# Weaving the third attention into its projections, with two more expert tiles resident and the norm sums reordered

### What does this kernel compute?

```python
def moba_attention(x, w_q, w_o, kb, vb, k_mean):   # 8 heads of 128; 256 tokens are one block: causal attention
    q = rotary((x @ w_q).reshape(B, S, H, dh), ...) * (dh ** -0.5)
    ...
    p = jax.nn.softmax(s_own, axis=-1)
    return (p @ v_own) @ w_o

def hier_moe(x, w_rg, b_rg, w_re, b_re, w_gate, w_up, w_down):   # 4 groups x 4 experts, one group, 2 experts a token
    ...
    for g in range(G):
        hg = jax.nn.silu(jnp.einsum('td,edf->tef', t, w_gate[g])) * jnp.einsum('td,edf->tef', t, w_up[g])
        y = y + jnp.einsum('tef,efd->td', hg * combine[:, g, :, None], w_down[g])

def second_block(x, ...):
    h = x
    h = h + retention(rms_norm(h, ret_norm[0]), ...)
    h = h + hier_moe(rms_norm(h, ffn_norm[0]), ...)
    kb, vb, k_mean = shared_kv(h, kv_norm, w_kv)
    h = h + moba_attention(rms_norm(h, attn_norm[0]), w_q[0], w_o[0], kb, vb, k_mean)
    h = h + hier_moe(rms_norm(h, ffn_norm[1]), ...)
    return rms_norm(h, final_norm)
```

### Which lines change?

Four things are done at once.

1. The third attention is woven: values of the second half, later queries and the first half (chunks 0 to 3) of the output projection are put between the steps of the eight heads, and the output projection is done in two halves with a residual addition for each. The score buffers move into the arena.
2. Two more places for expert tiles are made, in memory that is otherwise idle there. Gate tiles alternate between the slots (0, 3) and (6, 7), so those of a pair are asked for one pair earlier; from pair 7 on gates use (6, 7) alone.
3. For the norms at the start of the second attention and of retention each square is made right behind its chunk's x_high, and the product with ones stands one block of columns later; VectorE applies the norm of retention's queries and keys one block later.
4. The last output block of the second attention does all its second half behind the other three, and each residual comes ahead of the next weight split; the mask of the biases is added only at the two edges it touches, in eight pieces of another shape.

```diff
--- before.py
+++ after.py
...
+
+    HEADS2 = 8
+    FILL2 = {0: ("mv", 1, 0), 1: ("mv", 1, 1), 2: ("mq", 2), 4: ("mq", 3), 8: ("woa", 0), 9: ("woa", 1)}
+    ROT2 = {0: 1, 3: 2, 5: 3}
+    SPLIT2 = {5: (0,), 6: (1,), 7: (2, 3), 8: (4,), 9: (5,), 10: (6,)}
...
+    with nc.sbuf_tensor("ahead_a", [P, TILE], F32) as ahead_a:
+        pass
...
+    def expert_slot(s):
+
+        return {6: ahead_a[:, :], 7: ahead_b}[s] if s >= SLOTS else ring[:, s, :]
+
...
@@ -903,6 +962,10 @@
                                  A["w_dense"][bass.ds(i * 4 + (first + j), 1), :, :].rearrange("a p n -> p (a n)")
                                  ).then_inc(w_full[mlp_slots[name][j]], 16)
 
+        def gate_slots(p):
...
                 sp.wait_ge(*(tile_free(held[s]) if s < DENSE_SLOTS else (psum_full, read[segment_end[l] - 1])))
 
-            def load_pair(wait, row):
-
-                for w in range(3):
-                    for x in range(2):
-                        s = 3 * x + w
-                        wait(s)
-                        sp.dma_start(ring[:, s, :],
-                                     A["w_expert"][l, bass.ds(row(x) + w, 1), :, :].rearrange("a p n -> p (a n)")
-                                     ).then_inc(moe_w[l][s], 16)
-
+            def load_tile(s, row):
+
+                sp.dma_start(expert_slot(s), A["w_expert"][l, row, :, :]).then_inc(moe_w[l][s], 16)
 
             for w in range(3):
                 for x in range(2):
                     take_slot(3 * x + w)
-                    sp.dma_start(ring[:, 3 * x + w, :], A["w_expert"][l, 3 * x + w, :, :]).then_inc(
-                        moe_w[l][3 * x + w], 16)
-
-            def taken(p):
-                return lambda s: sp.wait_ge(moe[l]["pe"], p * 6 + pe_read[s % 3])
-
-            with sp.Fori(1, EXPERTS // 2 - 1) as p:
-                load_pair(taken(p), lambda x: p * 6 + 3 * x)
+                    load_tile(3 * x + w, 3 * x + w)
+            for x in range(2):
+                take_slot(6 + x)
+                load_tile(6 + x, 6 + 3 * x)
+            for p in range(1, EXPERTS // 2 - 1):
+                if p < EXPERTS // 2 - 2:
+                    sp.wait_ge(moe[l]["pe"], p * 6 + pe_read[0])
+                    for x in range(2):
+                        load_tile(gate_slots(p + 1)[x], 6 * (p + 1) + 3 * x)
+                for w in (1, 2):
+                    sp.wait_ge(moe[l]["pe"], p * 6 + pe_read[w])
+                    for x in range(2):
+                        load_tile(3 * x + w, 6 * p + 3 * x + w)
             sp.wait_ge(route_ready, l + 1)
             sp.wait_ge(item_ready, l + 1)
             pairs = sp.value_load(pairs_i[0:1, 0:1], min_val=EXPERTS // 2, max_val=PAIRS)
             with sp.Fori(EXPERTS // 2 - 1, pairs) as p:
                 e = [sp.value_load(expert_i[0:1, bass.ds(p * 2 + (x - EXPERTS + 2), 1)], min_val=0, max_val=EXPERTS - 1)
                      for x in range(2)]
-                load_pair(taken(p), lambda x: e[x] * 3)
+                for w in range(3):
+                    sp.wait_ge(moe[l]["pe"], p * 6 + pe_read[w])
+                    for x in range(2):
+                        s = 6 + x if w == 0 else 3 * x + w
+                        sp.dma_start(expert_slot(s),
+                                     A["w_expert"][l, bass.ds(e[x] * 3 + w, 1), :, :].rearrange("a p n -> p (a n)")
+                                     ).then_inc(moe_w[l][s], 16)
             return pairs
 
...
-        for j in range(8):
-            pool.tensor_tensor(bias_c[:, 2 * j:2 * j + 2, :], bias_c[:, 2 * j:2 * j + 2, :],
-                               const("maskt").unsqueeze(1).to_broadcast([P, 2, TW]), ALU.add).then_inc(bias_masked, 1)
+        for j in range(4):
+            for a in (META, META + REAL):
+                edge = bias_c[:, 4 * j:4 * j + 4, a:a + P]
+                pool.tensor_tensor(edge, edge, const("maskt")[:, a:a + P].unsqueeze(1).to_broadcast([P, 4, P]),
+                                   ALU.add).then_inc(bias_masked, 1)
...
-        def sums(i):
+        def sums(i, parts=(0,), whole=True):
 
             c0, T, _, _ = NORMS[i]
             o = take(("norm", i))
-            for x in range(2 if i == 5 else 1):
+            for x in parts:
...
-            mm.then_inc(sum_full, 1)
+            if whole:
+                mm.then_inc(sum_full, 1)
...
         columns(("kc", 0), xh, xl, T0, "norm2")
+        columns(("vc", 0), xh, xl, T0)
         sums(2)
-        columns(("vc", 0), xh, xl, T0)
...
             if s == N1 + 2:
-                for n in range(2, 4):
-                    half_product1(("out1", n), (4, 5), True, False)
+                half_product1(("out1", 2), (4, 5), True, False)
             if pv1(s) is not None:
                 values1(pv1(s))
-        for n in range(4):
+        for n in range(3):
             half_product1(("out1", n), (6,), False, False)
-        for n in range(4):
+        for n in range(3):
             half_product1(("out1", n), (7,), False, True)
+        half_product1(("out1", 3), (4, 5, 6, 7), True, True)
         mlp(1)
 
         for n in range(8):
             columns(("ret_qk", n), xhr, xlr, REAL, "norm5" if n == 0 else None)
             if n == 1:
-                sums(5)
+                sums(5, (0,), False)
+            if n == 2:
+                sums(5, (1,))
         for j in range(4):
             take(("ret_v", j))
             b0, c0 = uses["ret_v", j]["banks"][0], uses["ret_v", j]["quarter"]
...
             pairs = pe.value_load(pairs_i[0:1, 0:1], min_val=EXPERTS // 2, max_val=PAIRS)
-            with pe.Fori(0, pairs) as p:
+
+            def pair(p, gates, gate_loads):
+
                 pe.wait_ge(M["xe_act"], p + 1)
                 pe.wait_ge(M["xe_dve"], p + 1)
+                for s in gates:
+                    pe.wait_ge(moe_w[l][s], gate_loads)
...
-                    for x in range(2):
-                        pe.wait_ge(moe_w[l][3 * x + g], p * 16 + 16)
+                    if g == 1:
+                        for x in range(2):
+                            pe.wait_ge(moe_w[l][3 * x + 1], p * 16 + 16)
+                    w = [slot(s) for s in (gates if g == 0 else (1, 4))]
                     for k in range(KC):
...
                 mm.then_inc(M["pe"], 1)
+
+            with pe.Fori(0, EXPERTS // 4 - 1) as i:
+                pair(i * 2, (0, 3), i * 16 + 16)
+                pair(i * 2 + 1, (6, 7), i * 16 + 16)
+            pair(EXPERTS // 2 - 2, (0, 3), EXPERTS // 4 * 16)
+            with pe.Fori(EXPERTS // 2 - 1, pairs) as p:
+                pair(p, (6, 7), p * 16 - 48)
...
-        got(("mv", 1, 1))
-        for h in range(8 + 3):
-            if h < 8:
-                o = take(("mscore", h))
-                pe.matmul(o[:, 0:P], mq[:, h, 0:P], mk[:, h, 0:P], start=True, stop=True)
-                pe.matmul(o[:, P:384], mq[:, h, P:REAL], mk[:, h, :], start=True, stop=True).then_inc(psum_full, 1)
-            if 2 <= h < 10:
-                g = h - 2
+
+        def values2(j, tt):
+            rows(("mv", j, tt), weights(("kv", 2 + j)), 0, 512, xn, META + tt * P, META + (tt + 1) * P)
+
+        def half_product2(key, chunks):
+
+            o = take(key)
+            c0 = uses[key]["quarter"]
+            pe.wait_ge(wl_ready, c0 + 1)
+            for k in chunks:
+                pe.wait_ge(xl_ready, split_base["moba"] + k + 1)
+                for c in range(2):
+                    w = slice(2 * P * (k % 4) + P * c, 2 * P * (k % 4) + P * c + P)
+                    out_ = o[:, c * REAL:(c + 1) * REAL]
+                    pe.matmul(out_, wl[:, c0 % 4, w], xhr[:, k, :], start=(k == chunks[0] and c == 0), stop=False,
+                              skip_group_check=True)
+                    pe.matmul(out_, wh[:, c0 % 4, w], xlr[:, k, :], start=False, stop=False, skip_group_check=True)
+                    mm = pe.matmul(out_, wh[:, c0 % 4, w], xhr[:, k, :], start=False, stop=(k == chunks[-1]),
+                                   skip_group_check=True)
+            mm.then_inc(psum_full, 1)
+
+        for tt in range(2):
+            values2(0, tt)
+        columns(("mq", 0), xhr, xlr, REAL, "xq")
+        columns(("mq", 1), xhr, xlr, REAL)
+        turned("mq", 0, mtmp[:, 0, :])
+        for s in range(HEADS2 + 3):
+            if s < HEADS2:
+                pe.wait_ge(rope_done, 6 + 4 + s // 2 + 1)
+                o = take(("mscore", s))
+                pe.matmul(o[:, 0:P], mq[:, s, 0:P], mk[:, s, 0:P], start=True, stop=True)
+                pe.matmul(o[:, P:384], mq[:, s, P:REAL], mk[:, s, :], start=True, stop=True).then_inc(psum_full, 1)
+            if s in ROT2:
+                turned("mq", ROT2[s], mtmp[:, ROT2[s] % 2, :])
+            if s in FILL2:
+                key = FILL2[s]
+                if key[0] == "mv":
+                    values2(*key[1:])
+                elif key[0] == "mq":
+                    columns(key, xhr, xlr, REAL)
+                else:
+                    half_product2(key, range(4))
```

(195 more changed lines are left out.)

93 lines of the change are left out of this document (35 added, 58 removed).

### What does the profiler show before the change?

One profiled execution on the slowest core, in us unless ns is written; L12 is line 12 of the kernel. 1 busy time (PEld: TensorE's weight loads), 2 busy tenths in 40 slices (PEclk: granted clock), 3 DMA queues, 4 the chain that ended last, 5 costly groups with the idle time before them and its releaser, 6 DMA issues.

```text
span 1636.1 us, 25272 instructions
## 1 busy us (share of the span) xinstructions
PE 1514.5 (93%) x9938; PEld 1164.3 (71%) x9938; DVE 817.0 (50%) x1435; ACT 594.7 (36%) x1032; POOL 181.2 (11%) x171
## 2 busy tenths in 40 slices
PE   7998899998989999889989899999898989999997
PEld 6775899997679999888989754544657864444544
DVE  6867666676766666685566421111545441111213
ACT  4565544434654444534444211111424421111111
POOL 1000522253004332300000000000200000000000
PEclk9998999998999999989999899999999989999998
DMA  9041655444134545434511699999624169999993
GB/s 395 4 155 52 222 183 194 155 155 155 53 136 155 203 165 199 155 127 183 205 53 59 256 418 429 428 429 428 273 103 155 52 260 425 429 428 428 428 429 122
DMA packets 28753, 379.66 MB, mean 232 GB/s; under 512 B 3446, under 2 KB 4854, under 8 KB 5760
## 3 DMA queue, kind: packets, MB, share of 16 engines
q1 hardware_dynamic: 27312, 373.92, 57.3%
q0 software_dynamic: 928, 4.30, 0.7%
q10 hardware_dynamic: 432, 0.32, 0.1%
HBM read 377.45 MB, written 1.09 MB: 231 GB/s over the span
## 4 chain that ended last, share of the span: by engine, by line
PE 67%; DMA 16%; DVE 9%; ACT 3%; POOL 2%; issue 2%; SPq 0%; DVEq 0%; ACTq 0%; POOLq 0%
DMA ring<-w_expert_dram 15%; PE psum L1535 13%; PE psum L1071 13%; PE psum L1073 12%; PE psum L1072 12%; PE psum L1528 2%; PE psum L1093 2%; DVE weight_low L2101 2%; PE psum L1517 1%; POOL xn L1019 1%; PE psum L1428 1%; PE psum L1426 1%; PE psum L1427 1%; PE psum L1358 1%; PE psum L1348 1%
## 5 line engine op out<-in xcount | busy, mean ns | idle before, releaser
L1071 PE MATMUL psum<-x_high,weight_low 128*128 128x256 f32 (+1 forms) x1248 | 371.0, 297 | 32.9 <-DVE weight_low L2101 12.7
L1072 PE MATMUL psum<-x_low,weight_high 128*128 128x256 f32 (+1 forms) x1248 | 361.5, 290 | 0.0
L1073 PE MATMUL psum<-x_high,weight_high 128*128 128x256 f32 (+1 forms) x1248 | 361.5, 290 | 0.0
L2101 DVE TENSOR_TENSOR weight_low<-ring,weight_high 128x1024 fp32r<-128x1024 f32 x196 | 257.5, 1323 | 124.9 <-ACT weight_high L1682 124.4
L1535 PE MATMUL psum<-ring,xn 128*64 128x512 f32 x1152 | 263.2, 612 | 20.2 <-DMA ring<-w_expert_dram 19.8
L1071 PEld LDWEIGHTS psum<-x_high,weight_low 128*128 128x128 f32 x1248 | 242.8, 195 | 49.2 <-issue 21.7
L1682 ACT ACTIVATE weight_high<-ring 128x1024 fp32r<-128x1024 f32 x196 | 205.2, 1053 | 152.2 <-PE psum L1073 126.3
L1072 PEld LDWEIGHTS psum<-x_low,weight_high 128*128 128x128 f32 x1248 | 242.5, 194 | 1.7 <-issue 1.2
L1073 PEld LDWEIGHTS psum<-x_high,weight_high 128*128 128x128 f32 x1248 | 243.2, 195 | 0.0
L1535 PEld LDWEIGHTS psum<-ring,xn 128*64 128x64 f32 x1152 | 91.6, 141 | 188.1 <-issue 188.1
L1071 PE MATMUL psum<-hidden_high,weight_low 128*128 128x272 f32 (+1 forms) x512 | 147.2, 287 | 2.8 <-DVE hidden_low L2323 2.8
(11 more groups left out here) (339 smaller groups left out, 2114.3 us busy)
## 6 DMA issues: line engine op xcount, KB each, us to landing
ring<-w_expert_dram SPq DMA_DIRECT2D x108, 2048.0 KB, 16.0
ring<-w_dense_dram SPq DMA_DIRECT2D x68, 2048.0 KB, 8.2
arena<-scratch_dram POOLq DMA_DIRECT2D x1, 3328.0 KB, 12.8
constants_sb<-constants_dram SPq DMA_DIRECT2D x1, 1287.5 KB, 7.8
hT<-x_dram SPq DMA_DIRECT2D x1, 1088.0 KB, 5.2
constants_sb<-constants_dram SPq DMA_DIRECT2D x1, 1056.0 KB, 15.9
out_dram<-xn SPq DMA_DIRECT2D x8, 128.0 KB, 1.8
arena<-scratch_dram POOLq DMA_DIRECT2D x1, 832.0 KB, 14.2
```

Source lines behind the costliest of these rows:

```text
L1071: pe.matmul(o, wl[:, c % 4, cols], high, start=start, stop=False)
L1072: pe.matmul(o, wh[:, c % 4, cols], low, start=False, stop=False)
L1073: return pe.matmul(o, wh[:, c % 4, cols], high, start=False, stop=stop)
L2101: v.tensor_tensor(split_view(wl, (name, j), c), quarter_view((name, j), q), split_view(wh, (name, j), c).bitcast(F32), ALU.subtract).then_ ...
```

### How long did it take before?

| what | value |
|---|---|
| median of 3 runs | 1632.76 us |
| the profiled execution: its own time, span of the trace | 1637.88 us, 1636.1 us |
| TensorE busy (matmuls), weight loads | 1514.5 us (93%), 1164.3 us (71%) |
| VectorE, ScalarE, GpSimd busy | 817.0, 594.7, 181.2 us |
| mean granted TensorE clock | 0.962 of full speed |
| chain that ended last: PE, DMA, DVE | 67%, 16%, 9% |
| expert tiles | 108 loads of 2048 KB, median 16.0 us from issue to landing |

### What was expected?

TensorE was taken to bound the kernel nearly everywhere, DMA loads the later part of each expert stage. Terms 17.8 + 9 + 3 + 7 = 36.8 us gave 1596 us, taken as 1598 for small waits, range 1584 to 1614.

### Faster or slower?

New time over old: 0.9865, so faster.

The kernel after took 1610.6 us (median of 4 runs, 1608.45 to 1612.61), the kernel before 1632.92 us on the same chip: a ratio of 0.9865, 95% interval 0.9846 to 0.9884, 22.3 us less, or 1.4%. The profiled execution of before took 1637.88 us, 5 us over its median, that of after 1611.8 us, so the two traces differ by 26.1 us, some 4 us more than the medians do.

A forecast was written before the change was run, and what follows sets the result against it.

The forecast's parts named there:

- The third attention: Heads: woven projections fill TensorE's 4.9 us wait for the first queries and keep the clock up, about 7 us.
- The norms: Second attention and retention: earlier squares and a block in front cover 9 of 12.3 us waiting for GpSimd's folds.
- The expert places: Expert stages: two more resident tiles, 9.8 us of DMA time, cover 8.0 and 9.8 us of waits, about 17.8 us.
- The second MLP's start: Second MLP's first product: its 5.0 us input wait loses about 3, as three residuals are done under the last block.
- The prediction's way to a slower kernel: Woven heads: VectorE falls behind, 34 us more; norms and MLP start gain nothing; about 1649 us; chance of slower 0.03.

### Why was the prediction right on the side and too high in size?

The time came out at 1610.6 us, 22.3 us less than before; 1598 us were predicted, in a range that reached to 1614. The main cause of what was measured: the expert stages are 9.5 us shorter in the traces (5.1 and 4.4), because in each of them two pairs of experts run at TensorE's 26.9 us instead of DMA's 29.4 us; the third attention gives 4.7 us, and the rest comes in parts of 3 to 4 us at retention's norm and behind the second attention. In the four traces of kernels that load the experts as the kernel after does the stages take 222.2 to 224.3 and 281.2 to 283.2 us; in the kernel before, with six places put back, and with the gates asked for last they take 228.3 to 229.4 and 286.7 to 287.4 us. The main cause of the shortfall of 14.5 us from the summed 36.8, with 8.3 us of it: the two extra tiles stood in the wrong place of the load queue. The norms, with 5.5 us, come next.

- **The expert places: 17.8 us predicted, 9.5 us in the stages.** The step that failed is that two tiles loaded ahead, 9.8 us of DMA time, cover the waits for tiles. They were loaded ahead, but they were gates, for which TensorE didn't wait. Loads are issued in the order of the program, and as long as that fetched gates a pair early the ups of each pair had as many tiles ahead of them as before, so the pairs in the middle still waited, 6.7 us and 11.2 us in all against 8.0 and 11.8. The lead came back only where the early gates end, at pair 6. The waits were also no measure of what could be gained: a pair held up takes 29.4 us instead of 26.9, in part as matmuls at a lower clock, and with the loads in the order of need the first stage lost 11.2 us where TensorE had waited 8.0. Shown by two runs: with the same eight places taken in turn and loaded in the order of need the kernel took 1599.7 us, its stages 218.2 and 278.0 us, 11.2 and 9.4 us less than before, so the size of the term was to be had from these places; with the gates asked for behind the ups and downs it took 1614.6 us, its stages 228.9 and 286.7 us, as long as with six places (228.3 and 287.1 us), as the first loads then waited for places in use. With six places put back the kernel took 1615.0 us. That is 4.4 us over the kernel after where the stages say 8.1; the run's other stretches were shorter, at a higher granted clock, and that difference is not settled.
- **The norms: 9 us predicted, 3.5 us in the trace, 1.9 us by the runs.** The waits of 6.7 and 5.6 us for GpSimd's folds did go. But at the second attention others took the place of the 6.7 us: a block later TensorE waits 2.9 us for the normed values and 2.4 us for x_low, whose ScalarE steps now alternate with the squares, and the 24 us around run at a granted clock of 0.86 in the kernel before and after. With the old order put back the way from the norm before it into the second attention took 222.9 us, with the new one 222.7. The gain is all at retention, and there too a part came back: the waits between 660 and 720 us are 12.1 us in all with the old order put back and 8.6 us with the new, so 3.5 of the 5.6 us are gained. The run with the old order took 1.9 us more in all, which its interval doesn't tell from nothing. The prediction had named this loss and allowed 3.3 us for it, which was too little.
- **The third attention: 7 us predicted, 4.7 us in the trace, 3.7 us by the run with the stages put back.** The clock in the heads rose from 0.89 to 1.00 as forecast, and it is 0.89 again with the stages put back; over the whole third attention and router it stayed at 0.92. The other half failed: the wait of 4.9 us for the queries was not filled. It became three waits of 5.0 us together, since the queries of each later pair of heads are rotated on VectorE just before its scores. Without the weave this stretch took 168.4 and 169.6 us in two traces, with it 161.0 to 165.2 in six.
- **The second MLP's start: 3 us predicted, 3.5 us in the trace.** Its wait for x_low fell from 5.0 to 2.5 us. This part was not run alone, so its cause is argued and not shown.
- **The mask: no term.** The smaller mask was worth 1.5 us by the run with the old one put back, inside its interval, and 1.0 us in its trace.
- **The prediction's way to a slower kernel**, a VectorE that falls behind in every head, did not happen: three waits of at most 2.1 us.

By the traces' stretches, with the mask's 1.0 us alone in the first: 9.5 + 4.7 + 3.5 + 3.5 + 1.0 = 22.2 us, as much as the medians moved. The close agreement is in part luck, as each trace is one execution: with the same code the first expert stage differs by up to 2.0 us between traces and the third attention by up to 4.3 us. The single runs give smaller differences for most of these parts, with intervals of about 0.2% to either side, 3 to 4 us; of the six, only the run with the loads in the order of need lies clear of the kernel after (ratio to before 0.9772 to 0.9825, against 0.9846 to 0.9884).

### What carries over to other kernels?

When more buffers are given to a stream that bounds a stage, ask which tile the waiting engine waits for, count what stands ahead of it in the queue, and ask whether the places for that are free by then; a lead spent on a tile that nobody waits for buys nothing until the stream ends. Buffers taken in turn in the order of need gained 10.9 us more from the same memory than buffers that belong to a kind. And a wait that the trace names can be moved behind the next block without time being gained: compare the length of the stretch, not the list of waits.

### What was not expected of the hardware?

A stall can slow what comes behind it. In the kernel before, the 32 matmuls of the ups take 7.1 us; behind some of the waits of up to 2.3 us for tiles they take 8.8 us, with granted clocks of 0.84 and 0.59 in the 6 us behind the wait at 1021 us, so in part at the lower of its two levels (1.2 GHz instead of 2.4), then 1.00 again. It cost nothing there, since the loads set the pace: four pairs in a row started their ups 29.4 us apart (1021.82, 1051.19, 1080.59, 1109.95), two with ups of 8.8 us and two with 7.1. What it does is hide a part of the loss from the sum of the waits. The windows (us, PE, PEld, DVE, ACT, POOL, PEclk, DMA, GB/s):

```profile
1018.00:1021.00 3.00, 1.53 (x8) 0.29 (x4) 0.00 (x0) 0.60 (x1) 0.00 (x0) 1.00 1.03 437
1021.00:1024.00 3.00, 2.18 (x8) 0.87 (x10) 0.00 (x0) 0.00 (x0) 0.00 (x0) 0.84 1.02 437
1024.00:1027.00 3.00, 3.00 (x11) 1.11 (x9) 0.00 (x0) 0.00 (x0) 0.00 (x0) 0.59 1.01 431
1027.00:1030.00 3.00, 3.00 (x17) 1.18 (x14) 0.00 (x0) 0.00 (x0) 0.00 (x0) 1.00 0.98 415
```

GpSimd's mask slows VectorE. The timeline of VectorE and of GpSimd (start, us, engine, line) in the kernel after:

```profile
353.86 0.43 DVE L2455 TENSOR_TENSOR hidden_low<-arena,hidden_high 128x272 fp32r<-128x272 f32 x1
357.71 1.53 DVE L2455 TENSOR_TENSOR hidden_low<-arena,hidden_high 128x272 fp32r<-128x272 f32 x1
359.16 0.77 DVE L2466 TENSOR_TENSOR hT<-hT,psum 128x272 f32<-128x272 f32 x2
...
354.15 13.38 POOL L1106 TENSOR_TENSOR arena<-arena,constants_sb 128x512 f32<-128x512 f32 x8
```

and in the kernel with the old mask:

```profile
352.94 0.43 DVE L2453 TENSOR_TENSOR hidden_low<-arena,hidden_high 128x272 fp32r<-128x272 f32 x1
356.24 2.23 DVE L2453 TENSOR_TENSOR hidden_low<-arena,hidden_high 128x272 fp32r<-128x272 f32 x1
358.39 0.77 DVE L2464 TENSOR_TENSOR hT<-hT,psum 128x272 f32<-128x272 f32 x2
...
353.23 20.89 POOL L1104 TENSOR_TENSOR arena<-arena,constants_sb 128x832 f32<-128x832 f32 x8
```

An operation of 0.43 us takes 1.53 us beside additions of 1.7 us each (13.38 / 8) and 2.23 us beside additions of 2.6 us (20.89 / 8); the one that reads PSUM keeps its 0.77 us for two in both. The Trainium skill, "SBUF — State Buffer", section "SBUF: two separate sides", says that a VectorE operation with two SBUF inputs and a GpSimd operation that reads SBUF share a port pair, which the one that starts first holds for its whole instruction while the other is blocked. The traces agree, with the delay growing with the length of one addition: 1.1 us beside 1.7, 1.8 us beside 2.6.
